# Expert weights in whole 2 MB transfers, and down matrices as four neighbouring rows per partition

## What was changed

Gate and up matrices move as whole 2 MB transfers, 16 KB to each partition, with one semaphore for the gate and one for the up matrices in place of two each. SyncE waits for the last gate matmul of a pass before it issues any of the next gate matrices, and for the last down matmul before it issues the up matrices of experts 0 and 1; TensorE waits for all four whole matrices before it begins on them. Partition p of a down matrix holds rows 4p to 4p+3, where it held p, p+128, p+256 and p+384; the transpose of the hidden units picks every fourth column to match. The first two down matrices of a pass so read 16 KB in one piece per partition; the last two still come in four transfers of 512 KB with 4 KB per partition, and these rows are now 16 KB apart in memory.

```diff
-    wd_v = w_down.rearrange("e (c p) d -> e p c d", p=P)
+    wd_v = w_down.rearrange("e (p c) d -> e p c d", p=P)
...
-        gate_loaded = [sem(f"gate_loaded{h}") for h in range(2)]
-        up_loaded = [sem(f"up_loaded{h}") for h in range(2)]
+        gate_loaded, up_loaded = sem("gate_loaded"), sem("up_loaded")
...
-            def load_halves(p, view, at, js, loaded, h):
+            def load_whole(p, view, at, js, loaded):
 
                 for j in js:
-                    words = slice(h * 2048, (h + 1) * 2048)
-                    sp.dma_start(slots[at[j]][:, words], expert(view, p, j)[:, words]).then_inc(loaded[h], 16)
+                    sp.dma_start(slots[at[j]], expert(view, p, j)).then_inc(loaded, 16)
...
-                for h in range(2):
-                    sp.wait_ge(gate_done if h else gate_half, n + 1)
-                    load_halves(q, wg_v, G_AT, range(TEAM), gate_loaded, h)
+                sp.wait_ge(gate_done, n + 1)
+                load_whole(q, wg_v, G_AT, range(TEAM), gate_loaded)
                 load_last_two(p, n)
-                for h in range(2):
-                    load_halves(q, wu_v, U_AT, (2, 3), up_loaded, h)
-                for h in range(2):
-                    sp.wait_ge(down_done[1] if h else down_half, n + 1)
-                    load_halves(q, wu_v, U_AT, (0, 1), up_loaded, h)
+                load_whole(q, wu_v, U_AT, (2, 3), up_loaded)
+                sp.wait_ge(down_done[1], n + 1)
+                load_whole(q, wu_v, U_AT, (0, 1), up_loaded)
                 for j in range(2):
                     load_down(q, j)
...
-                    for h, done in enumerate((gate_half, gate_done)):
-                        pe.wait_ge(gate_loaded[h], 64 * n + 64)
-                        team(2, w_gate, range(4 * h, 4 * h + 4), xg, slice(0, FF), KT).then_inc(done, 1)
+                    pe.wait_ge(gate_loaded, 64 * n + 64)
+                    team(2, w_gate, range(KT), xg, slice(0, FF), KT).then_inc(gate_done, 1)
...
+                    pe.wait_ge(up_loaded, 64 * n + 64)
                     for h, done in enumerate((up_half, up_done)):
-                        pe.wait_ge(up_loaded[h], 64 * n + 64)
                         team(3, w_up, range(4 * h, 4 * h + 4), xg, slice(0, FF), KT).then_inc(done, 1)
...
-                        ins = pe.transpose(ps[:, 0, f * P:(f + 1) * P], hid[:, f * P:(f + 1) * P], ident[:, :])
+                        ins = pe.transpose(ps[:, 0, f * P:(f + 1) * P], hid[:, f:FF:FT], ident[:, :])
...
-                        if f == FT // 2 - 1:
-                            ins.then_inc(down_half, 1)
```

More of the change, by code:

```diff
@@ L282, in hybrid_block @@
         xg_act, xg_dve = sem("xg_act"), sem("xg_dve")
-        gate_half, up_half, down_half = sem("gate_half"), sem("up_half"), sem("down_half")
+        up_half = sem("up_half")
         gate_done, up_done, silu_done, hid_ready = sem("gate_done"), sem("up_done"), sem("silu_done"), sem("hid_ready")
@@ L379, in _ @@
                 quarter(5, wg_v[2][:, bass.ds(i * 1024, 1024)], i)
-            for h in range(2):
-                sp.sem_inc(gate_loaded[h], 48)
+            sp.sem_inc(gate_loaded, 48)
             with sp.Fori(0, GI) as i:
@@ L412, in _ @@
             sp.wait_ge(chunk_used, CH * (Q_WRET + 2))
-            for h in range(2):
-                load_halves(0, wg_v, G_AT, (3,), gate_loaded, h)
+            load_whole(0, wg_v, G_AT, (3,), gate_loaded)
             sp.wait_ge(b_ready, KT // 2)
-            for h in range(2):
-                load_halves(0, wu_v, U_AT, (0,), up_loaded, h)
+            load_whole(0, wu_v, U_AT, (0,), up_loaded)
             sp.wait_ge(lo_ready, CH * QUADS)
-            for h in range(2):
-                load_halves(0, wu_v, U_AT, (1,), up_loaded, h)
+            load_whole(0, wu_v, U_AT, (1,), up_loaded)
             sp.wait_ge(chunk_used, CH * QUADS)
-            for h in range(2):
-                load_halves(0, wu_v, U_AT, (2, 3), up_loaded, h)
+            load_whole(0, wu_v, U_AT, (2, 3), up_loaded)
             for j in range(2):
```

## What the kernel has to compute

```python
def hier_moe(h, w_gr, b_gr, w_er, b_er, w_gate, w_up, w_down):
    ...
    y = jnp.zeros((N, D_MODEL), jnp.float32)
    for grp in range(N_EXPERT_GROUPS):
        a = jnp.einsum('nd,edf->enf', h, wg[grp])
        u = jnp.einsum('nd,edf->enf', h, wu[grp])
        hid = jax.nn.silu(a) * u * gate[:, grp].T[:, :, None]
        y = y + jnp.einsum('enf,efd->nd', hid, wd[grp])
    return y
```

## Where the time went without the edit

| | |
|---|---|
| timed, median of 3 | 828.68 us |
| profiled execution, its own time | 828.76 us |
| its span in the trace | 827.0 us |
| TensorE matmul busy | 598.7 us (72%) |
| VectorE, ScalarE busy | 247.8 us (30%), 216.6 us (26%) |
| moved by DMA | 255.79 MB, mean 309 GB/s |
| packets | 109348, of them 93712 under 8 KB |

### Its profile

How to read it: one execution, slowest core, us unless ns; L and a number is a source line. 1 busy time by engine, 2 the same in 40 slices (tenths; PEclk the granted TensorE clock), 3 DMA queues, 4 the chain that set the end, 5 groups by cost and what they waited for, 6 DMA issues and landing times.

```text
span 827.0 us, 12110 instructions
## 1 busy us (share of the span) xinstructions
PE 598.7 (72%) x4486; PEld 426.1 (52%) x4487; DVE 247.8 (30%) x427; ACT 216.6 (26%) x306; POOL 11.2 (1%) x25
## 2 busy tenths in 40 slices
PE   3999999999999999749391490590690680870966
PEld 3999999999999998643140140230320320320321
DVE  6676584756664457340000000000000000000001
ACT  4454544566545434210020010010110200200201
POOL 2000000000000000000000000000000000000000
PEclk9999999999999999859796696695695795895898
DMA  6545526478786557966999999999999999999994
GB/s 207 162 110 140 165 82 180 134 240 247 241 265 188 190 181 257 358 249 257 415 419 419 416 418 421 414 417 421 416 414 423 416 415 420 418 416 418 419 412 171
DMA packets 109348, 255.79 MB, mean 309 GB/s; under 512 B 7952, under 2 KB 69520, under 8 KB 93712
## 3 DMA queue, kind: packets, MB, share of 16 engines
q1 hardware_dynamic: 109040, 255.36, 81.9%
q10 hardware_dynamic: 288, 0.17, 0.1%
HBM read 254.45 MB, written 1.05 MB: 309 GB/s over the span
## 4 chain that ended last, share of the span: by engine, by line
PE 56%; DMA 20%; SPq 17%; issue 3%; DVE 3%; ACT 1%; DVEq 0%; ACTq 0%
PE ps L989 55%; DMA ring<-in_w_down 19%; SPq L401 10%; SPq L410 7%; DMA gain<-in_g_mix 1%; ACT work L561 1%; DVE hn L690 1%; DVE hn L865 0%; ACT work L626 0%; PE ps L1068 0%; PE ps L1092 0%; DVE hn L983 0%; PE ps L1002 0%; DVE hT L698 0%; DVE split L666 0%
## 5 line engine op out<-in xcount | busy, mean ns | idle before, releaser
L989 PE MATMUL ps<-store,work 128*32 128x512 f32 x128 | 73.9, 733 | 183.0 <-DMA ring<-in_w_down 183.0
L989 PE MATMUL ps<-ring,work 128*32 128x512 f32 x896 | 187.0, 613 | 1.0
L666 DVE TENSOR_TENSOR split<-ring,split 128x768 fp32r<-128x768 f32 (+2 forms) x132 | 120.6, 933 | 92.1 <-ACT split L515 91.6
L989 PE MATMUL ps<-hT,split 128*128 128x256 f32 x1152 | 142.2, 286 | 1.8 <-DVE hT L698 1.8
L989 PEld LDWEIGHTS ps<-hT,split 128*128 128x128 f32 x1152 | 140.6, 194 | 2.9 <-issue 2.3
L515 ACT ACTIVATE split<-ring 128x768 fp32r<-128x768 f32 (+2 forms) x132 | 107.4, 825 | 119.5 <-PE ps L989 84.0
L989 PEld LDWEIGHTS ps<-store,work 128*32 128x32 f32 x128 | 15.3, 131 | 233.0 <-issue 215.0
L989 PE MATMUL ps<-mid,work 128*32 128x512 f32 x256 | 130.4, 663 | 0.0
L989 PE MATMUL ps<-split,hT 128*128 128x256 f32 (+2 forms) x672 | 106.4, 316 | 0.0
L989 PEld LDWEIGHTS ps<-split,hT 128*128 128x128 f32 x672 | 98.1, 190 | 4.4 <-issue 0.5
L970 DVE COPY work<-ps 128x512 f32<-128x512 f32 x8 | 5.5, 692 | 260.9 <-PE ps L989 260.9
(11 more groups left out here) (163 smaller groups left out, 459.4 us busy)
## 6 DMA issues: line engine op xcount, KB each, us to landing
ring<-in_w_up SPq DMA_DIRECT2D x48, 1024.0 KB, 17.7
ring<-in_w_gate SPq DMA_DIRECT2D x42, 1024.0 KB, 21.4
ring<-in_w_in SPq DMA_DIRECT2D x96, 192.0 KB, 3.3
oRT_slot<-in_w_gate SPq DMA_DIRECT2D x16, 1024.0 KB, 20.8
mid<-in_w_up SPq DMA_DIRECT2D x16, 1024.0 KB, 14.8
store<-in_w_down SPq DMA_DIRECT2D x8, 2048.0 KB, 22.0
hT_slot<-in_w_down SPq DMA_DIRECT2D x8, 2048.0 KB, 26.7
mid<-in_w_down SPq DMA_DIRECT2D x32, 512.0 KB, 20.2
```

The source lines that it names most:

```text
L666: dve.tensor_tensor(split[:, s, 1, 0:n], raw(s, n), split[:, s, 0, 0:n].bitcast(F32), ALU.subtract).then_inc(lo_ready, 1)
L989: return pe.matmul(o, lhsT=l, rhs=r, start=start, stop=stop, skip_group_check=shared)
```

## Timing with the edit

Change in run time: -0.5%.

The kernel after takes 824.19 us (median of 5 runs, 823.3 to 824.8) against 828.56 us for the kernel before, run beside it: a ratio of 0.995, with a 95% interval of 0.9938 to 0.9962. It is faster by 4.4 us. The forecast was 829.4 us, with 824.5 to 833.0 as the range.

What follows compares the result with a forecast made beforehand. The prediction took the kernel to be bound by its transfers from 380 us on. It summed 828.7 - 3.4 (longer runs) + 3.4 (later start), about nothing, leaned a little to slow and predicted 829.4 us, range 824.5 to 833.0.

Steps and rivals of the forecast that it cites:

- the transfers bind: From 380 us on, 16 DMA engines are full (share 1.00 to 1.04), moving 413 to 420 GB/s whatever TensorE does.
- later waits on engines cost nothing there: In the steady passes from 380 us on, later waits on engines are free as long as the queue holds work.
- the 8 MB that the prediction named: In a steady pass, some 8 MB of up and down data are still queued when the gate slots come free.
- The late start: At the first gate transfers, one wait on the last gate matmul delays the whole saturated stretch by 3.4 us, never won back.
- the rate term: Gate, up and first two down matrices: 16 KB runs save 0.28 and 0.2 us per pass, about 3.4 us over seven.
- The mechanism: In the weight transfers, a fixed cost per run: 16 KB gives another 0.7% on gate and up, 2% on first two down.
- the forecast's own way: For the whole kernel, 828.7 us minus 3.4 us from faster transfers plus 3.4 us from the delayed stream: about nothing.
- two terms of nearly equal size: Over the weight stream, 3.4 us saved by longer runs against 3.4 us lost by its later beginning.
- The rival: In the weight stream, 16 KB runs no faster or last two down matrices slowed: 832.1 us; slower overall had chance 0.38.

## Afterwards

### Why the prediction was wrong

**The main cause.** The kernel is faster because the transfers that bound it read longer runs: 16 KB in place of 8 KB for gate and up matrices, and in place of 4 KB for the first two down matrices of a pass. A pass of 25.2 MB went from 60.24 to 59.19 us, 7.0 us over the stream; the later start gave 3.06 us of that back. The new down reads alone gave 0.46 us of that (59.78 us per pass) and the whole gate and up matrices alone 0.59 us (59.65 us); together 1.05 us, the gain of the whole change. (From the first gate transfer to the last pass the two alone won 2.7 and 3.8 us, the whole change 7.0.) Splitting each partition's 16 KB of the whole gate and up matrices into two runs of 8 KB, with everything else as in the kernel after, took their 0.59 us away again (59.82 us per pass, 828.39 us timed). So it is the run that pays, and not the number of transfers or of semaphores.

**What held.** The prediction said that from 380 us on the transfers bind, that later waits on engines cost nothing there, and that only the rate and the start of the stream can move the end. The waits moved as said: TensorE came to wait 16.8 us for up matrices, and the end did not see it. The queue held less than the 8 MB that the prediction named, by the stages' borders an estimated 7 MB when the gate slots came free before and 5 MB with the later wait, but it did not run dry (418 to 431 GB/s in nearly every slice). The late start was right in size and in kind: 3.4 us were forecast, the first gate transfers went 3.06 us later, and the later wait put alone into the kernel before made it 2.9 us slower (831.15 us).

**The step that failed.** It was the size of the rate term: the prediction read 419 and 420 GB/s for 8 KB runs and 414 and 413 for 4 KB runs, a step of 1.4%. From it, it put the gain at 0.28 us per pass for gate and up and 0.2 us for the first two down matrices, 3.4 us over seven passes. Each alone gave about twice that, 0.59 and 0.46 us, and the stream gained 7.0 us. Three of the four windows behind those readings reached over a border between stages, so 4 KB stretches held some 8 KB traffic and the other way round; a window also counts all bytes of a packet where the packet starts, which shifts it further at such a border. The fourth, the one at 420 GB/s, lay within its stage. Cut further inside the stages, the same trace of the kernel before reads (windows: stretch, busy by engine, PEclk, DMA share, GB/s; up, first two down, gate, last two down; the two of 8 us still hold some 8 KB packets at their edges):

```profile
655.00:667.00 12.00, 11.29 (x98) 5.79 (x94) 0.69 (x1) 4.16 (x5) 0.00 (x0) 1.00 1.02 423
671.00:679.00 8.00, 7.49 (x68) 2.30 (x61) 1.02 (x2) 0.00 (x0) 0.00 (x0) 1.00 1.02 409
684.00:696.00 12.00, 0.00 (x0) 0.00 (x0) 0.00 (x0) 0.00 (x0) 0.00 (x0) 0.50 1.01 422
700.00:708.00 8.00, 1.66 (x8) 0.46 (x12) 0.00 (x0) 0.00 (x0) 0.00 (x0) 0.50 1.02 409
```

The step from 4 to 8 KB is 422.5 against 409, 3.3%. The mechanism, a fixed cost for each run, was right, and the traces' records of single packets show it. Between 400 and 780 us a packet of 4 KB took 163.3 ns on average and one of 8 KB 313.8 ns in the kernel before, and one of 16 KB 614.9 ns in the kernel after: two packets take 12.8 ns more than one of twice their length at the first doubling, and 12.7 ns at the second. Packets overlap a little (DMA share 1.01 to 1.02), so less than that is won. The new down reads alone spared each of the 16 engines 48 packets per pass and won 0.46 us, 9.6 ns for each; the whole gate and up matrices alone spared 64 and won 0.59 us, 9.2 ns for each.

With the right rates the forecast's own way would have been near. At 409 and 422.5 GB/s over 16 engines a 4 KB run takes 160.2 ns of one engine and an 8 KB run 310.2 ns, 10.2 ns less than two of 4 KB. Taking 10.2 ns off two 8 KB runs gives 610.2 ns, or 429.6 GB/s, where the kernel after read 426 to 428. Gate and up, 16.78 MB per pass, then go from 39.7 to 39.1 us, and the first two down matrices, 4.19 MB, from 10.3 to 9.8 us: 1.15 us per pass, 8.1 us over seven, and 828.7 + 3.4 - 8.1 = 824.0 us against 824.19 measured. That this estimate comes so near is in part luck, as the stream gained 7.0 us and not 8.1, and the start cost 3.06 us and not 3.4. The net of two terms of nearly equal size hung on the one that was read loosely.

The Trainium skill's page "DMA: Bandwidth & Descriptors", in its section "Why small descriptors are slow (HBM only)", states a fixed overhead for each packet and fixed metadata for each DMA operation, and explains the loss of small descriptors by them. The trace agrees that there is a cost per run, and shows that it still matters here: from 4 to 8 KB runs the rate rose by 3.3%. The same page of the Trainium skill, in its section "Rules for kernel authors", asks for 128 partitions and at least 1 MiB per DMA for most bandwidth. The runs agree in that 2 MB transfers in 8 KB runs were no quicker than 1 MB ones (59.82 and 59.78 us per pass).

**The rival.** As the strongest way to end slower the prediction named 16 KB runs that are no faster, or last down matrices slowed by rows 16 KB apart. Neither happened: with the new down reads alone those two matrices went at 407 GB/s, against 409 in the kernel before, and a 4 KB packet took 162.9 ns on average, against 163.3.

### What to carry to other kernels

Where a stream of weights keeps the DMA engines full, lay the data out so that each partition reads one long run: 4, 8 and 16 KB runs went at 409, 422 and some 428 GB/s here, while the size of the transfer around them made no difference between 1 and 2 MB. Look for the moment at which the stream starts: a wait that is free in the steady state costs its whole length there, here 3.1 of 7.0 us won. To price a rate, cut windows inside one stage of the stream, and let them be long against a packet: windows over a stage's border did most to halve the step on which the forecast hung. The length of a pass, read over several passes, is a firmer measure than any window.

### What the runs showed of the hardware that was not expected

Rows of 4 KB read 16 KB apart, instead of in one block of 512 KB, were as quick (407 and 409 GB/s; 162.9 and 163.3 ns for a packet). Halving the number of gate and up transfers and of their semaphore updates, with the runs left at 8 KB, gained nothing (59.82 us per pass, against 59.78 with halves of 1 MB and the same down reads). With whole gate and up matrices in 16 KB runs the windows of the last two down matrices read a little lower (401 to 403 GB/s against 409), with the old down rows as with the new ones. The packets themselves were no slower, 163.2 and 162.8 ns against 163.3, and the lengths of the passes add up without it; these windows begin amid 16 KB packets whose bytes count before them, which lowers a window of 8 us by an estimated 2 to 3% ((615 - 163) / 2 = 226 ns for each engine).
